# Attention with a third pair of score banks, and one accumulator pair that is copied out before the division

## The edit

The scores get three pairs of banks (0 to 5), and TensorE makes the scores of step i+3 before the product of step i. The accumulators get one pair (6 and 7). After an item VectorE copies both banks to two buffers in memory and takes reciprocal and product from there; TensorE's first product of the next item waits for both copies. The number of PT buffers stays three.

```diff
@@ buffers and semaphores
+        accs = [aview(70 * KB + j * 2 * KB, 2 * KB, F32) for j in range(2)]
...
+        s_acc = sem("acc_evac_done")
@@ TensorE, attention
-                    pe.wait_ge(s_pt, max(n0 + i - 1, 0))
+                    pe.wait_ge(s_pt, max(n0 + i - 2, 0))
...
-                        ins = pe.matmul(bank((i % 2) * 2 + par), lhsT=kT2[rows, hp // 2, kc * 128:(kc + 1) * 128],
+                        ins = pe.matmul(bank((i % 3) * 2 + par), lhsT=kT2[rows, hp // 2, kc * 128:(kc + 1) * 128],
...
                 scores(1)
+                scores(2)
...
-                    if i + 2 < 256:
-                        scores(i + 2)
-                    if kc == 0 and it >= 2:
-                        pe.wait_ge(s_ot, (s * 16 + it - 1) * 2)
+                    if i + 3 < 256:
+                        scores(i + 3)
+                    if kc == 0 and it >= 1:
+                        pe.wait_ge(s_acc, (s * 16 + it) * 2)
...
-                        ins = pe.matmul(bank((4 if it % 2 == 0 else 6) + par), lhsT=va, rhs=PT[i % 3][:, par * 512:(par + 1) * 512],
+                        ins = pe.matmul(bank(6 + par), lhsT=va, rhs=PT[i % 3][:, par * 512:(par + 1) * 512],
@@ ScalarE, attention
-                    act.activation(out=PT[i % 3][:], in_=pp[i % 2][:, :], func=AF.Exp, scale=0.125).then_inc(s_pt, 1)
+                    act.activation(out=PT[i % 3][:], in_=pp[i % 3][:, :], func=AF.Exp, scale=0.125).then_inc(s_pt, 1)
@@ VectorE, attention
                     dve.wait_ge(s_pv, s * 256 + (it + 1) * 16)
                     for par in range(2):
+                        r = (s * 16 + it) * 2 + par
+                        dve.wait_ge(s_ot, max(r - 1, 0))
+                        dve.tensor_copy(out=accs[par], in_=bank(6 + par)).then_inc(s_acc, 1)
+                    for par in range(2):
                         nb, db = par * 64, (1 - par) * 64
                         r = (s * 16 + it) * 2 + par
-                        acc = bank((4 if it % 2 == 0 else 6) + par)
-                        dve.wait_ge(s_ot, max(r - 1, 0))
-                        dve.reciprocal(out=rec[par][nb:nb + 64, :], in_=acc[db:db + 64, :]).then_inc(s_rec, 1)
+                        dve.wait_ge(s_acc, r + 1)
+                        dve.reciprocal(out=rec[par][nb:nb + 64, :], in_=accs[par][db:db + 64, :]).then_inc(s_rec, 1)
                         dve.wait_ge(s_rec, r + 1)
-                        dve.tensor_tensor(out=hm[nb:nb + 64, 4 + hp, c0:c0 + 512], in0=acc[nb:nb + 64, :],
+                        dve.tensor_tensor(out=hm[nb:nb + 64, 4 + hp, c0:c0 + 512], in0=accs[par][nb:nb + 64, :],
                                           in1=rec[par][nb:nb + 64, :], op=ALU.mult).then_inc(s_ot, 1)
```

## The program it belongs to

```python
def gqa_attention(q, k, v, q_norm, k_norm):
    ...                       # heads of 64, RMSNorm on q and k, rotary
    def attend_block(q_blk):
        scores = jnp.einsum('bqhgd,bkhd->bhgqk', q_blk, k).astype(jnp.float32) * scale
        p = jax.nn.softmax(scores, axis=-1).astype(v.dtype)
        return jnp.einsum('bhgqk,bkhd->bqhgd', p, v)
...
x = x + 0.5 * swiglu(rms_norm(x, ffn1_norm), ffn1_w_gate, ffn1_w_up, ffn1_w_down)
h = rms_norm(x, mix_norm)
u = h @ w_in
...
x = x + jnp.concatenate([f_out, a_out], axis=-1) @ w_out
x = x + 0.5 * swiglu(rms_norm(x, ffn2_norm), ffn2_w_gate, ffn2_w_up, ffn2_w_down)
```

## The kernel as it stood

| | before |
|---|---|
| time, median (lowest to highest of 3 runs) | 3193.09 us (3191.74 to 3488.85) |
| the profiled execution: its time, its span | 3195.38 us, 3192.5 us |
| busy TensorE / VectorE / ScalarE | 87% / 47% / 32% of the span |
| exponentials (L818) | 512, mean 1075 ns |
| products with the values (L657) | 1024, mean 387 ns of those recorded |
| reciprocals (L1012) | 64, mean 3354 ns |
| first and last exponential of sequence 1 | 848.7 and 1085 us |

### One profiled run, no edit

How to read it: one execution, slowest core, us unless ns; L and a number is a source line. 1 busy time by engine, 2 the same in 40 slices (tenths; PEclk the granted TensorE clock), 3 DMA queues, 4 the chain that set the end, 5 groups by cost and what they waited for, 6 DMA issues and landing times.

```text
span 3192.5 us, 38793 instructions; the slowest of 8 cores (3185.0 to 3192.5 us)
## 1 busy us (share of the span) xinstructions
PE 2778.2 (87%) x13005; PEld 1192.0 (37%) x13258; DVE 1490.4 (47%) x1894; ACT 1018.7 (32%) x1465; POOL 244.4 (8%) x256
## 2 busy tenths in 40 slices
PE   6999998833599999999989999987436998999998
PEld 2444444411222244444434444443222223444443
DVE  3444344533355654444644334445334556444445
ACT  3211133111499731112421111331116997211122
POOL 1000000022200000000000000001221001000000
PEclk9999998966799999999999999999668999999999
DMA  8233304300100205223353222131001002052211
GB/s 180 35 46 40 40 1 86 49 5 0 15 1 1 40 1 73 35 34 77 100 120 49 36 36 40 21 79 40 1 0 16 1 1 40 1 80 36 32 39 79
DMA packets 84412, 128.36 MB, mean 40 GB/s; under 512 B 12032, under 2 KB 59264, under 8 KB 84224
## 3 DMA queue, kind: packets, MB, share of 16 engines
q0 software_dynamic: 70256, 77.21, 17.8%
q1 hardware_dynamic: 13968, 48.67, 4.8%
HBM read 186.29 MB, written 16.78 MB: 64 GB/s over the span
## 4 chain that ended last, share of the span: by engine, by line
PE 84%; DVE 5%; issue 4%; POOL 2%; ACT 2%; DMA 1%; DVEq 0%; POOLq 0%; SPq 0%; ACTq 0%
PE pp L492 19%; PE pp L467 19%; PE pp L473 19%; PE pp L657 8%; PE pp L641 6%; PE pp L599 3%; POOL arena L398 2%; PE pp L584 2%; PE pp L440 1%; PE pp L669 1%; PE pp L604 1%; PE pp L524 1%; PE pp L529 1%; DVE arena L979 1%; PE pp L573 1%
## 5 line engine op out<-in xcount | busy, mean ns | idle before, releaser
L467 PE MATMUL pp<-hm,arena 128*128 128x512 bf16 x2750 | 664.1, 381 | 27.9 <-ACT hm L703 14.5
L879 DVE TENSOR_TENSOR arena<-pp,arena 128x512 bf16<-128x512 f32 x352 | 243.2, 691 | 928.7 <-PE pp L473 903.4
L473 PE MATMUL pp<-hm,arena 128*128 128x512 bf16 (+1 forms) x2772 | 663.0, 380 | 2.3
L492 PE MATMUL pp<-arena 128*128 128x512 bf16 (+1 forms) x2749 | 649.5, 380 | 9.1 <-DVE x_sb L896 4.3
L715 ACT ACTIVATE arena<-pp 128x512 f32<-128x512 f32 x352 | 209.9, 597 | 1322.3 <-PE pp L467 1319.0
L896 DVE SCALAR_TENSOR_TENSOR x_sb<-pp,x_sb 128x512 f32<-128x512 f32 x768 | 522.7, 691 | 124.9 <-PE pp L492 116.7
L818 ACT ACTIVATE arena<-pp 128x1024 bf16<-128x1024 f32 x512 | 471.7, 1075 | 6.7 <-PE pp L641 6.2
L467 PEld LDWEIGHTS pp<-hm,arena 128*128 128x128 bf16 (+1 forms) x2816 | 273.4, 98 | 357.6 <-issue 39.4
L492 PEld LDWEIGHTS pp<-arena 128*128 128x128 bf16 (+1 forms) x2816 | 271.4, 97 | 357.0 <-issue 67.2
L473 PEld LDWEIGHTS pp<-hm,arena 128*128 128x128 bf16 (+1 forms) x2816 | 276.7, 98 | 332.5 <-issue 3.3
L1012 DVE RECIPROCAL arena<-pp 64x512 f32<-64x512 f32 x64 | 214.7, 3354 | 230.4 <-PE pp L657 229.4
(11 more groups left out here) (94 smaller groups left out, 1405.5 us busy)
## 6 DMA issues: line engine op xcount, KB each, us to landing
arena<-ffn_w_gate POOLq DMA_DIRECT2D x20, 1024.0 KB, 13.0
arena<-ffn_w_up POOLq DMA_DIRECT2D x20, 1024.0 KB, 18.3
arena<-ffn_w_down POOLq DMA_DIRECT2D x20, 1024.0 KB, 10.1
x_sb<-x SPq DMA_DIRECT2D x32, 512.0 KB, 10.5
y<-arena SPq DMA_DIRECT2D x32, 512.0 KB, 3.5
arena<-csmat SPq DMA_DIRECT2D x16, 512.0 KB, 9.5
arena<-w_in POOLq DMA_DIRECT2D x4, 1024.0 KB, 11.9
arena<-w_out POOLq DMA_DIRECT2D x4, 1024.0 KB, 14.1
```

What stands on the lines that cost most here:

```text
L467: ins = pe.matmul(bank(gb, fsz), lhsT=wg[b][:, dc, ci * 128:ci * 128 + fsz], rhs=hm[:, dc, tb * 512:(tb + 1) * 512], start=(dc == 0), stop ...
L473: ins = pe.matmul(bank(ub, fsz), lhsT=wu[b][:, dc, ci * 128:ci * 128 + fsz], rhs=hm[:, dc, tb * 512:(tb + 1) * 512], start=(dc == 0), stop ...
L492: ins = pe.matmul(bank(4 + Q % 3), lhsT=actbuf[i % 2][0:fsz, ci, tt * 128:(tt + 1) * 128], rhs=wd[b][0:fsz, ci, dh * 512:(dh + 1) * 512], ...
L879: dve.tensor_tensor(out=actbuf[i % 2][0:fsz, ci, :], in0=bank(1 if U % 2 == 0 else 3, fsz), in1=silubuf[U % 2][0:fsz, :], op=ALU.mult).the ...
```

## On the chip

The edit cost 0.85% of the run time.

| | before | after |
|---|---|---|
| time, median | 3192.87 us | 3222.01 us |
| ratio after / before, 95% interval | | 1.0085 [1.0063, 1.0106] |
| the profiled execution: its time, its span | 3195.38, 3192.5 us | 3221.9, 3219.2 us |
| first exponential of sequence 1 to the first addition behind it (core 5) | 246.8 us | 260.4 us |

By the ratio the kernel is slower by 0.85%, some 27 us, within 2%; the two medians lie 29.1 us apart.

The account below looks back on a forecast made before the run. The prediction took ScalarE's exponentials, not the score banks, to bound the attention stage; 33 us at the item switches and 3 us for the last items' copies made +36 us, so 3229 us, range 3213 to 3244.

Parts of the forecast that it names:

- the sum, +36 us: Whole kernel: 33 us at the changes of work item plus 3 us for the last items' copies, slower in all.
- ScalarE sets the pace, not the score banks: Attention stage: one exponential starts every 0.91 us, ScalarE's own pace, which a third pair of scores cannot quicken.
- The switch: Change of work item: accumulation waits for both bank copies, so ScalarE loses about 1.1 us at 15 switches, twice: 33 us.
- the release of TensorE: Change of work item: about 0.15 us from the end of the two copies until TensorE starts its accumulation pair.
- 957.4 less 956.25: Change of work item: accumulation known done near 957.4; the exponential needing it would have started at 956.25.
- The end of the stage: Last item: two copies before its reciprocals, with nothing to cover them, cost 1.4 us, twice, 3 us.
- A microsecond or so: Each stage's start, granted clock 0.50: the three banks may save this much; left out of the sum.
- The rival: Switch waits of some 1.5 us drop TensorE's clock to 0.50: further 1.0 to 1.5 us at 30 switches, about 3270 us; 0.06.

## Afterwards

### Why the prediction was right

The prediction was 3229 us with a range of 3213 to 3244, and no change beyond 2%. The kernel took 3222.01 us against 3192.87, ratio 1.0085 [1.0063, 1.0106]. Mechanism and sign held; the sum, +36 us, was too large by a quarter to a third: the ratio makes 27 us, the medians lie 29 apart.

**The main cause.** With one accumulator pair the first product of an item waits for two copies out of PSUM, and the three buffers for exponentials let ScalarE go on for only two exponentials past the one that this product takes. So it stops at each change of item, for 0.78 us, and an item lasts 15.56 us where it mostly was 14.68. With the wait taken out (and the copies reading a buffer in memory, since the banks were no longer safe to read) the time was 3191.8 to 3193.8 us, that of the kernel before on the same chip (3192.0 to 3194.1). With the wait kept and a fourth buffer for exponentials added it was 3205.7 to 3208.7: about half of the cost lay in the buffers' number.

**ScalarE sets the pace, not the score banks: right.** That rested on an operation of the same size elsewhere that started 0.92 us after the one before it. With three pairs of score banks and the wait taken out, 251 exponentials in a row, their inputs ready early, ended 0.917 us apart; between two stops after the change it was 0.917 as well. Before, the mean was 0.921, as a few started late. A third pair covers those delays, 1.3 us a sequence with the 0.3 us at its start, and quickens no step. The Trainium skill (ScalarE: Activation LUTs, section What ACT_TABLE_LOAD costs) puts an activation with immediate scale and bias at 186 ns + 0.833 ns per column, with an overlap of about 93 ns between neighbours; by that page an estimate of 946 ns for 1024 columns. The traces have 917, 3% less.

**The switch: right in kind, mis-sized.** The prediction counted the time from the start of the two copies to the next exponential, and set it against when that exponential would have run. The step that failed in size is the term "about 1.1 us at each of 15 switches, twice: 33 us". It measured 0.84 us each, 25 us. Its parts: two copies were put at 1.4 us one behind the other and took 1.29, since the second starts 0.60 us after the first; the release of TensorE was put at 0.15 us, for which no row of before was given, and happened to be 0.15 (copies' end 914.06, product 914.21); from the product's start to the exponential were put 0.78 us and it was 0.74 (914.21 to 914.95). With what the prediction had rounded up (its parts make 2.33), the exponential came 2.18 us behind the start of the copies and not 2.38. Next, a record's start is not the engine's: a queued exponential is recorded with up to 0.07 us of waiting behind its predecessor (1.09 us, against 1.02 when it had waited for its input), so the exponential that was late would, undisturbed, have begun that much later than the record of before suggests, and lost that much less. Of the 1.15 us that its times make (957.4 less 956.25) that leaves 0.88, which is an item of 15.56 us against the usual 14.68. The last 0.04 are the late starts in the items before, 14.74 us on the average, which the third pair now covers.

**The end of the stage: close.** Two copies with nothing to cover them were put at 1.4 us a sequence; the way from the last exponential to the first addition grew by 1.2 us.

**What was left out.** "A microsecond or so" saved at each stage's start, where the granted clock was 0.50, measured 0.3 us: ScalarE stood idle there for 0.48 + 0.48 us where it had been 0.49 + 0.48 + 0.29.

**What it did not see.** The third pair does help at the switch. With two pairs of score banks put back, and all else of the change kept, ScalarE stopped for 1.05 us and not 0.78, and an item lasted 15.83 us and not 15.56: 8 us in 30 changes. The pair repays part of a cost that making room for it has brought; the 1.3 us a sequence are all that it gives beside that.

**The rival did not come.** It was that the wait might drop TensorE's clock to half at each switch, for about 3270 us. The granted clock stayed at 1.00 of full speed through the items after, as before; TensorE's waits of 1.23 us and, once, 1.6 us between products leave it alone.

**Dividing from memory gains nothing.** The reciprocal takes 3341 ns from memory and 3354 from PSUM, the multiplication 686 and 689. The Trainium skill (VectorE: DVE Perf Modes, section Rules for kernel authors) gives two ways for elementwise work on a matmul's output: accept the slower rate of a PSUM source, or copy to memory on the core first if many operations follow. Here two follow for each head, on half of the partitions, and neither is even 1% faster for the copy; what the copy buys is the banks' freedom, 1.29 us after VectorE starts on them instead of some 8.

### What to carry to other kernels

Before banks are given to a deeper ring of inputs, look at the distance between the ends of successive operations on the engine that consumes them: if it equals that engine's back-to-back distance elsewhere, the ring can at best cover a wait and never quicken the steps. A single accumulator with a copy puts that copy in TensorE's path at every change of item, and what it costs is the part of the wait that the leading engine's free buffers and finished inputs do not cover; here one more 2 KB buffer was worth half of it. The rings along the path (scores, exponentials) are to be looked at together, since the one that runs out first sets the lead: with two score pairs and three buffers the stop of 1.05 us ended with the scores, with three and three that of 0.78 us with the product, with three and four that of 0.33 us with the scores again.

### What the runs showed of the hardware

- An activation's record holds its waiting behind the one before. The same exponential is recorded with 1.02 us where it waited for its input, up to 1.09 us with two score pairs and a median of 1.34 us with three pairs and no wait, while 0.917 us pass from one end to the next. The mean of one is thus no measure of the engine's pace; the distance between ends is.
- TensorE has little to spare. When it catches up behind the wait, a step of two scores and two products takes it 0.84 to 0.86 us (914.21, 915.05), against 0.917 for the exponentials that bound it before.
- Neighbouring copies out of PSUM on VectorE overlap by 0.08 us (two of 686 ns in 1.29 us).
